# Eight attention items move into the projections, and compression's first layer takes two positions per product

### Which function is being tuned?

```python
h = _modulate(_rms_norm(x, norm1_g[l]), shift1, scale1)
proj = h @ w_in[l]
fq, fk, fv, fz, nq, kc, vc, ksl, vsl, kw, vw, gz = jnp.split(proj, split_at, axis=-1)
fq = _rms_norm(_heads(fq, FOX_HEADS), fox_q_norm[l])
fk = _rms_norm(_heads(fk, FOX_HEADS), fox_k_norm[l])
log_f = jax.nn.log_sigmoid(fz.astype(jnp.float32) + b_forget[l].astype(jnp.float32))
o_fox = _fox_attention(fq, fk, _heads(fv, FOX_HEADS), log_f)       # 8 heads, causal, with decay
nq = _rms_norm(_heads(nq, NSA_HEADS), nsa_q_norm[l])
k_cmp = _rms_norm(_compress(_heads(kc, NSA_KV_HEADS), cmp_pe_k[l], cmp_w1_k[l], cmp_w2_k[l]), cmp_k_norm[l])
v_cmp = _compress(_heads(vc, NSA_KV_HEADS), cmp_pe_v[l], cmp_w1_v[l], cmp_w2_v[l])
...                                                                # compressed, selected and window branches
mix = jnp.concatenate([o_fox, o_nsa], axis=-1) @ w_out[l]
x = x + gate1[:, None, :] * mix
h = _modulate(_rms_norm(x, norm2_g[l]), shift2, scale2)
x = x + gate2[:, None, :] * (jnp.square(jax.nn.relu(h @ w_up[l])) @ w_down[l])
```

### What was edited?

The items of the eight forgetting heads no longer run in the attention stage. Each is spread over the units of the projections from the third unit of the selected keys' block (`FOX_FROM`) on: scores one unit after its start, maximum and exponential at two, normalise and turn at three, copy at four, values at five; a new item starts every third unit. They use one buffer of each kind, where the attention stage had two. For this the projections' order is split: the forgetting heads' queries run with the value blocks, the other queries with the last blocks. Their two result banks are copied to the storage of the first two forgetting keys. The key and value storage so freed is given to the ring of weights at once when the ring grows, and it grows 8 pieces earlier. The attention stage keeps 16 items, taken group by group and branch by branch, with three steps of four compression pieces each ahead of them.

In compression's first layer, a product has two positions' windows as stationary operand (128 columns, as before) and two positions' weights as moving operand (512 wide, before one position's 256). The useful results are two blocks, rows 0 to 63 with columns 0 to 255 and rows 64 to 127 with columns 256 to 511. They are copied out, and a product with a 128x64 matrix of two stacked identities adds the halves and turns them at once. SiLU then works on 128x128 in place of 64x256. The windows of compression's values are set by DVE in place of POOL.

```diff
-    rest = [(b, u) for b in range(B_FV, B_Q) for u in units_of(b)]
-    own = [(b, u) for b in OWN for u in range(8)]
-    for i, unit in enumerate(rest):
-        out += [unit] + own[i * len(own) // len(rest):(i + 1) * len(own) // len(rest)]
+    for blocks, mine in (((B_FV, B_FV + 1), OWN[0:2]), ((B_SLC, B_WIN, B_CMP), OWN[2:4])):
+        rest = [(b, u) for b in blocks for u in units_of(b)]
+        own = [(b, u) for b in mine for u in range(8)]
+        for i, unit in enumerate(rest):
+            out += [unit] + own[i * len(own) // len(rest):(i + 1) * len(own) // len(rest)]
...
+FOX_FROM = UNIT[B_SLC, EARLY[B_SLC]]
...
-GROW = PLACE["w", UNIT_OUT]
+GROW = PLACE["w", UNIT_CMP + 8]
...
+        fqT = s.qraw[:, NSA * HD:2 * NSA * HD].rearrange("p (h t) -> p h t", h=FOX)
+        p, pT = work[:, 0:T], work[:, T:2 * T]
+        aux = work[0:ND, 2048:2048 + P].bitcast(BF16).rearrange("p (i t) -> p i t", i=2)
+        nmax, rsum, rinv = ssq[:, 0:1], ssq[:, 1:2], ssq[:, 2:4]
...
+        at = lambda n, first: (n - FOX_FROM - first) // 3 if 0 <= n - FOX_FROM - first < 3 * FOX and (n - FOX_FROM - first) % 3 == 0 else None
...
+            def read_queries(t):
+                act.wait_ge(fq_turned, t + 1)
+                nc.scalar.activation(fqT[:, 4 * t:4 * t + 4, :].rearrange("p h t -> p (h t)"), s.mb[2][:, :], ACT.Copy,
+                                     scale=s.fq_gain[:, :]).then_inc(fq_read, 1)
+
+            def fox_exp(i):
+                act.wait_ge(max_ready, i + 1)
+                if i:
+                    act.wait_ge(pt_done, i)
+                nc.scalar.activation(p, s.mb[1][:, :], ACT.Exp, bias=nmax, accum_out=rsum).then_inc(p_ready, 1)
+
+            def fox_copy(i):
+                act.wait_ge(pt_done, i + 1)
+                if i:
+                    act.wait_ge(pv_done, i)
+                nc.scalar.activation(pT, s.mb[2][:, :], ACT.Copy).then_inc(pt_ready, 1)
+
+            def keep_out(t):
+                act.wait_ge(pv_done, 4 * t + 4)
+                nc.scalar.activation(s.fkT[:, t, :], s.mb[0][:, :], ACT.Copy).then_inc(out_kept, 1)
...
+                if at(n, 2) is not None:
+                    fox_exp(at(n, 2))
+                if at(n, 4) is not None:
+                    fox_copy(at(n, 4))
+                if n - FOX_FROM in (1, 9):
+                    read_queries((1, 9).index(n - FOX_FROM))
+                if n - FOX_FROM in (16, 28):
+                    keep_out((16, 28).index(n - FOX_FROM))
...
+            def turn_queries(t):
+                pe.wait_ge(fq_normed, 4 * t + 4)
+                if t:
+                    pe.wait_ge(pt_ready, 2)
+                for h in range(4):
+                    mm = nc.tensor.transpose(s.mb[2][:, h * P:(h + 1) * P], s.qraw[:, (NSA + 4 * t + h) * HD:(NSA + 4 * t + h + 1) * HD],
+                                             s.ident)
+                mm.then_inc(fq_turned, 1)
+
+            def fox_scores(i):
+                if i == 0:
+                    pe.wait_ge(scaled, 4)
+                    pe.wait_ge(s.gates_ready, 1)
+                    pe.wait_ge(s.key_read, 8)
+                    pe.wait_ge(aux_set, 1)
+                else:
+                    pe.wait_ge(p_ready, i)
+                bank = s.mb[1]
+                nc.tensor.matmul(bank[:, :], s.ident_bf[:, :], s.mask_bf[:, :], start=True, stop=False, skip_group_check=True)
+                pe.wait_ge(aux_ready, i + 1)
+                nc.tensor.matmul(bank[:, :], aux[:, i % 2, :], s.auxR[:, :], start=False, stop=False, skip_group_check=True)
+                pe.wait_ge(fq_read, i // 4 + 1)
+                nc.tensor.matmul(bank[:, :], fqT[:, i, :], s.fkT[:, i, :], start=False, stop=True,
+                                 skip_group_check=True).then_inc(s_done, 1)
+
+            def fox_turn(i):
+                pe.wait_ge(pn_ready, i + 1)
+                if i:
+                    pe.wait_ge(pt_ready, i)
+                if i == 2:
+                    pe.wait_ge(fq_read, 2)
+                for b in range(TM):
+                    mm = nc.tensor.transpose(s.mb[2][:, b * P:(b + 1) * P], p[:, b * P:(b + 1) * P], s.ident)
+                mm.then_inc(pt_done, 1)
+
+            def fox_values(i):
+                pe.wait_ge(pt_ready, i + 1)
+                if i == 4:
+                    pe.wait_ge(out_kept, 1)
+                for b in range(TM):
+                    mm = nc.tensor.matmul(s.mb[0][:, (i % 4) * P:(i % 4 + 1) * P], s.fv[:, b, i * HD:(i + 1) * HD],
+                                          pT[:, b * P:(b + 1) * P], start=i % 4 == 0 and b == 0, stop=b == TM - 1,
+                                          skip_group_check=True)
+                mm.then_inc(pv_done, 1)
...
+                if n - FOX_FROM in (-1, 7):
+                    turn_queries((-1, 7).index(n - FOX_FROM))
+                if at(n, 3) is not None:
+                    fox_turn(at(n, 3))
+                if at(n, 5) is not None:
+                    fox_values(at(n, 5))
+                if at(n, 1) is not None:
+                    fox_scores(at(n, 1))
...
+            def fox_aux(i):
+                if i >= 2:
+                    dve.wait_ge(s_done, i - 1)
+                nc.vector.tensor_scalar(aux[:, i % 2, :], s.decay[:, 0:P], s.base[0:ND, C_M1 + i:C_M1 + i + 1],
+                                        s.base[0:ND, C_M2 + i:C_M2 + i + 1], ALU.mult, ALU.add).then_inc(aux_ready, 1)
+
+            def fox_maximum(i):
+                dve.wait_ge(s_done, i + 1)
+                if i:
+                    dve.wait_ge(p_ready, i)
+                nc.vector.tensor_reduce(nmax, s.mb[1][:, :], AX.X, ALU.max, negate=True).then_inc(max_ready, 1)
+
+            def fox_normalise(i):
+                dve.wait_ge(p_ready, i + 1)
+                nc.vector.tensor_scalar(rinv[:, 0:1], rsum, 1e-30, None, ALU.max).then_inc(r_ready, 1)
+                dve.wait_ge(r_ready, 2 * i + 1)
+                nc.vector.reciprocal(rinv[:, 1:2], rinv[:, 0:1]).then_inc(r_ready, 1)
+                dve.wait_ge(r_ready, 2 * i + 2)
+                nc.vector.tensor_scalar(p, p, rinv[:, 1:2], None, ALU.mult).then_inc(pn_ready, 1)
 
...
+                        if at(n, 3) is not None:
+                            fox_normalise(at(n, 3))
...
+                if at(n, -1) is not None:
+                    fox_aux(at(n, -1))
+                if at(n, 2) is not None:
+                    fox_maximum(at(n, 2))
...
-        ITEMS = FOX + 2 * NSA
...
+        ITEMS = 2 * NSA
+        FIRST = 3
...
-        UNITS_AT = {1: (0, 1, 2), 2: (3, 4, 5), 3: (6, 7), 4: (8, 9, 10), 5: (11, 12, 13), 6: (14, 15)}
-        SCALE_AT = range(10, 10 + POOL_EARLY - POOL_FIRST)
-        CMP_AT = {19: 0, 21: 1}
-        OUT_AT = {5: 0, 9: 1, 19: 2, 25: 3}
+        UNITS_AT = {0: (0, 1, 2, 3), 1: (4, 5, 6, 7), 2: (8, 9, 10, 11), 3: (12, 13), 4: (14, 15)}
+        SCALE_AT = range(7, 7 + POOL_EARLY - POOL_FIRST)
+        CMP_AT = {15: 0, 17: 1}
+        OUT_AT = {6: 0, 8: 1, 16: 2, FIRST + ITEMS + 2: 3}
...
+        def item(i):
+            g, br = divmod(i // 4, 2)
+            return g, br, 4 * g + i % 4
...
-            guards |= {k: (s_done, FOX) for k in FK_SLOTS}
+            guards = {k: (xb_vector, 6) for k in KCV_SLOTS}
+            guards |= {FK_SLOTS[0]: (o_lo, 2)}
             guards |= {k: (turned, TASK["keys", 3] + 1) for k in KRAW_SLOTS}
             guards |= {k: (turned, TASK["rotated", 1] + 1) for k in Q_SLOTS}
-            guards |= {k: (pv_done, FOX) for k in FV_SLOTS}
...
-                pe.wait_ge(xl, 4 * kv + min(v // 2 + v % 2, 3) + 1)
-                wh, wl = (x[:, n % HL].rearrange("p (l n) -> p l n", l=4) for x in (s.w_hi, s.w_lo))
-                for e in range(4):
-                    pos = 4 * v + e
-                    c = slice(pos * 64, pos * 64 + P)
-                    mm = three_products(nc, s.mb[1][:, 0:CMP_HID], xb_hi[:, c], xb_lo[:, c], wh[:, e, :], wl[:, e, :],
-                                        pos == 0, pos == CMP_LEN - 1)
+                pe.wait_ge(xl, 4 * kv + v // 2 + 1)
+                wh, wl = halves(s, n)
+                for e in range(2):
+                    c = slice((2 * v + e) * P, (2 * v + e + 1) * P)
+                    mm = three_products(nc, s.mb[1 - kv][:, :], xb_hi[:, c], xb_lo[:, c], wh[:, e, :], wl[:, e, :],
+                                        (v, e) == (0, 0), (v, e) == (7, 1))
                 mm.then_inc(s.unit_used, 1)
...
                 elif kind == "hidden":
+                    pe.wait_ge(fold_set, 1)
+                    pe.wait_ge(h_kept, 2 * i + 2)
+                    for c in range(2):
+                        mm = nc.tensor.matmul(bank[:, c * 64:(c + 1) * 64], both[:, c * P:(c + 1) * P], fold[:, :], start=True, stop=True)
+                elif kind == "layer2":
                     pe.wait_ge(h_vec, 3 * i + 3)
-                    for c in range(2):
```

(125 more changed lines are left out.)

203 lines of the change are left out of this document (92 added, 111 removed).

### What does the profiler show before the change?

The page is one execution under the profiler, slowest core; times in us unless marked ns, Lnnn a source line. Parts: engine busy times, 40 slices in busy tenths (PEclk is TensorE's granted clock), DMA queues, the critical chain, the costliest instruction groups (busy, mean ns, idle before and its releaser), DMA issues. The chain is left out here.

```text
span 953.7 us, 10777 instructions; the slowest of 8 cores (944.3 to 953.7 us)
## 1 busy us (share of the span) xinstructions
PE 871.4 (91%) x3806; PEld 680.5 (71%) x3816; DVE 787.6 (83%) x1053; ACT 513.3 (54%) x754; POOL 121.0 (13%) x79
## 2 busy tenths in 40 slices
PE   5888999999899999999787868899999999999997
PEld 3666788888687777778576646667677777777775
DVE  6978888888879787988888575788888888889887
ACT  5233322143443333433554656677777777777774
POOL 0000000000000000000693146210111111110000
PEclk9778788999899999999898889999999999999999
DMA  8989999999899999998355464897899999999995
GB/s 265 328 239 337 308 321 289 303 330 306 255 311 311 333 328 320 325 317 306 111 166 182 177 242 158 263 315 256 271 325 335 320 334 323 321 335 322 334 325 202
DMA packets 75174, 272.96 MB, mean 286 GB/s; under 512 B 8390, under 2 KB 9033, under 8 KB 74608
## 3 DMA queue, kind: packets, MB, share of 16 engines
q1 hardware_dynamic: 75024, 272.15, 87.8%
q0 software_dynamic: 96, 0.12, 0.0%
HBM read 271.59 MB, written 0.52 MB: 285 GB/s over the span
## 5 line engine op out<-in xcount | busy, mean ns | idle before, releaser
L333 ACT ACTIVATE w_hi<-w_raw 128x1024 fp32r<-128x1024 f32 x175 | 184.1, 1059 | 218.3 <-DMA w_raw<-in_weights 168.7
L339 DVE TENSOR_TENSOR w_lo<-w_raw,w_hi 128x1024 fp32r<-128x1024 f32 x175 | 225.0, 1298 | 71.3 <-ACT w_hi L333 68.9
L339 DVE TENSOR_TENSOR w_lo<-keys_values,w_hi 128x1024 fp32r<-128x1024 f32 x150 | 191.8, 1294 | 27.5 <-ACT w_hi L333 24.2
L333 ACT ACTIVATE w_hi<-keys_values 128x1024 fp32r<-128x1024 f32 x150 | 158.8, 1061 | 48.6 <-PE product_bank L431 48.4
L429 PE MATMUL product_bank<-w_hi,act_hi 128*128 128x512 f32 x384 | 159.8, 416 | 22.3 <-DVE w_lo L339 11.0
L349 DVE CUSTOM_DVE_ANT_0 w_raw<-w_raw,c_spread 128x1024 f32<-128x1024 f32 x145 | 172.9, 1218 | 6.0 <-DMA w_raw<-in_ada 5.8
L430 PE MATMUL product_bank<-w_lo,act_hi 128*128 128x512 f32 x384 | 157.4, 410 | 0.0
L431 PE MATMUL product_bank<-w_hi,act_lo 128*128 128x512 f32 x384 | 157.3, 410 | 0.0
L429 PE MATMUL product_bank<-w_hi,o_hi 128*128 128x512 f32 x320 | 134.0, 419 | 10.5 <-DVE w_lo L339 5.1
L431 PE MATMUL product_bank<-w_hi,o_lo 128*128 128x512 f32 x320 | 125.5, 392 | 0.0
L430 PE MATMUL product_bank<-w_lo,o_hi 128*128 128x512 f32 x320 | 125.3, 392 | 0.0
(11 more groups left out here) (255 smaller groups left out, 1197.1 us busy)
## 6 DMA issues: line engine op xcount, KB each, us to landing
w_raw<-in_weights SPq DMA_DIRECT2D x175, 512.0 KB, 7.7
keys_values<-in_weights SPq DMA_DIRECT2D x150, 512.0 KB, 11.0
w_raw<-in_ada SPq DMA_DIRECT2D x149, 512.0 KB, 7.3
keys_values<-in_ada SPq DMA_DIRECT2D x12, 512.0 KB, 6.5
front_work<-in_ada SPq DMA_DIRECT2D x9, 512.0 KB, 9.2
keys_values<-in_x SPq DMA_DIRECT2D x3, 1024.0 KB, 11.0
act_slots<-in_ada SPq DMA_DIRECT2D x6, 512.0 KB, 20.3
front_work<-in_x SPq DMA_DIRECT2D x1, 1024.0 KB, 16.4
```

The source lines that it names most:

```text
L333: nc.scalar.activation(s.w_hi[:, n % HL], s.slots[SLOT[i]], ACT.Copy).then_inc(s.w_hi_ready, 1)
L339: nc.vector.tensor_tensor(s.w_lo[:, n % HL], s.slots[SLOT[i]], s.w_hi[:, n % HL].bitcast(F32), ALU.subtract).then_inc(s.w_lo_ready, 1)
```

### What were the times without the change?

| What | Value |
| --- | --- |
| Time, median of 3 runs | 950.92 us (950.71 to 973.39) |
| The profiled execution's own time | 955.55 us |
| Its span on core 0, the slowest of 8 | 953.7 us |
| PE, DVE, ACT, POOL busy | 91%, 83%, 54%, 13% |
| HBM read over the span | 271.59 MB, 285 GB/s with the 0.52 MB written |
| First and last maximum of an item | at 462.7 and 589.2 us |
| Busy from 800 to 900 us: PE, DVE, DMA | 99.29 us, 88.63 us, all the time |

### What happened to the run time?

New time over old: 1.0232, so slower.

The change made the kernel slower: 1.0232 times the time of before, 95% interval 1.0168 to 1.0296, on a median of 950.82 us before. That it is slower is clear of the noise; whether by more than 2% is not. The changed kernel's executions without a disturbed die took 967.99, 973.38 and 974.32 us; two others, at 980.61 and 985.92 us, had one die at a lower clock and are left out, which is why the plain median, 977.0 us, lies above them.

A forecast was written before the change was run, and what follows sets the result against it. The prediction took PE, DVE and transfers to leave little room in the projections, and DVE to pace compression without the items. 28 us less in attention and 15 us more in front gave -13 us: 938 us, range 921 to 955.

The forecast's parts named there:

- 28 us less in attention: Attention stage: 20 us from compression's stretch, 4 us for the eighth item, 4 us for turned queries and factors.
- The stretch loses 20 of 60 us, since DVE sets its pace and is freed of the items: Attention, compression's sixteen units: seven items shared 60 us with them; DVE sets the pace without the items, 20 us less.
- Sixteen w_lo are 27 us, and without the items' 10 us some 40 of the 60 us remain: Compression's sixteen units on DVE: w_lo at 1.68 us each, 27 us in all; some 40 of 60 us remain.
- The wider products save 25 us of PE: Compression's first layer: six 512-wide products replace twelve 256-wide, 3.9 us becomes 2.3 us per unit, 25 us over sixteen.
- 4 us for the eighth item and 4 us for turned queries and factors: Attention stage: 4 us less for the eighth item moved out, 4 us less for the turned queries and factors.
- The projections pay 15 us: Last 120 us of projections: eight items add 20 to 29 us of PE, partly overlap, so 15 us more expected.
- The strongest way to slower: Projections: DVE, in order, waits for scores behind product units, w_lo comes late; front grows 35 us, time about 958 us.
- Out and MLP keep their length: Out and MLP stages, after attention: no change in length expected.

### Why was the prediction wrong?

The forecast was 13 us faster: 28 us less in attention, 15 us more in the projections. Measured by stage, in the mean of the cores of the two profiled executions, attention lost 7.0 us (139.6 to 132.6 us) and started 20.6 us later (at 473.1 us after, 452.5 us before). The timed kernel was 1.0232 times as long.

The main cause is that the eight items cost the projections, where PE was already nearly full (busy for 103 of the last 112 us), some 22 us, and that attention, where their work had been nearly free, gave back only 7 us. With the items left out of the changed kernel, the projections ended 21.7 us earlier, attention stayed as long (133.4 us), and the time was 0.9959 of before, against 1.0232 with them. With the items' work emptied in place in the kernel before, attention was 4.6 us shorter and the time 0.9982 (0.9939 to 1.0025) of before.

In the following, "the stretch" is the time of the sixteen weight pieces of compression's first layer, and w_lo is DVE's low part of a weight piece.

- *The stretch loses 20 of 60 us, since DVE sets its pace and is freed of the items.* This step failed, and with it most of the 28 us. The stretch took 53.0 us before and 58.6 us after. Before, the items filled waits: POOL rotated queries and keys without a pause from 465 to 509 us and, in between, set the windows that later pieces needed. That chain went on unchanged when the items were emptied: the stretch still took 51.5 us, and PE's waits for w_lo grew from 5.5 to 11.8 us on one core. The forecast took the items' 10 us of DVE for time that the stretch would give back. It did not look at POOL, which was busy 9.6 to 9.9 of 10 us from 468 to 498 us and slowed DVE: with most of POOL's rotation left out of the kernel before, the stretch took 43.9 us.
- *Sixteen w_lo are 27 us, and without the items' 10 us some 40 of the 60 us remain.* The w_lo were sized well: fifteen took 25.7 us after. The rest of the sum does not close, for 60 less 10 is 50, and it leaves out a term: DVE also took over four window operations from POOL, 7.4 us (3.94 and 3.42 us for two pairs). With no items between the groups of pieces, PE stood behind these two pairs for 7.55 and 5.8 us. Handing these windows back to POOL took only 2.3 us off the stretch, for POOL's work then slowed w_lo to 1.9 and 2.1 us and delayed the keys.
- *The wider products save 25 us of PE.* This was wrong in size: at full clock six of them take 1.4 us per piece, and so did the twelve narrow ones. The recorded durations, 327 and 389 ns, overlap and are no pace. By itself, compression's new first layer gave 1.0017 (0.999 to 1.0044).
- *4 us for the eighth item and 4 us for turned queries and factors.* The start of the stage was 5.6 us shorter (9.4 to 3.8 us), and what follows the stretch, now with 14 items in place of 17, 7.1 us. The two, 12.7 us, are more than the 8 forecast; the longer stretch took 5.6 us of it again, and 7.0 us are all that attention gave back.
- *The projections pay 15 us.* The direction and mechanism were right, the size too small: the forecast hoped that part of PE's recorded busy time was overlap that items could use, and it was not. From the same weight piece to the start of attention the projections took 23.5 us more with the items than without them, and PE was busy for 21.2 us more (124.6 less 103.4 us, mean of the cores).
- *The strongest way to slower: low parts come late behind DVE's waits for scores.* It did not happen so. PE's recorded waits in the projections were 7.0 us in four waits for the scaled probabilities and 1.4 us for a w_lo; the products themselves filled the time.
- *Out and MLP keep their length.* This held, within 1 us in the mean of the cores.

PE's granted clock in the stretch was 0.90 before and 0.73 after on one core, and could be taken for the cause: six products took 2.56 us in its slow parts, where starts lie 0.43 us apart, and 1.4 us in the fast ones. Idle products in the holes raised the clock to 0.84 on the same core; the stretch was 2.2 us shorter, and the time stayed at 1.0216 (1.019 to 1.0242) of before. So the low clock followed at least in part from the holes, and it explains at most a part of the slower kernel.

Two things are not settled. The 5.6 us by which the stretch grew are not shared out: handing back the windows gave 2.3 us and filling the holes 2.2 us, but the two were not run together. And the timed difference, some 22 us, exceeds the 12.4 us between the two profiled executions.

### What carries over to other kernels?

Work that fills another chain's waits is nearly free, so before moving it, empty it in place: that shows what the work itself costs there (here 4.6 us of the stage). It is no upper bound, for the waits and the order of the emptied work stay; the move took these along too and gave back 7.0 us, the other parts of the change included. At the new place it costs its full length on the engine that is full there (here some 22 us). Look at every engine of the old stage, also one with a small share of the whole: POOL was busy 13% of the span and 96% and more where it mattered. Take the pace of products from the distance of their starts, not from their recorded durations.

### What did the runs show of the hardware?

POOL's elementwise work slows DVE's. A w_lo (a subtraction of 128x1024 elements on DVE), which reads two operands from SBUF, takes 1.22 us in the projections, where POOL is idle, and up to 2.29 us beside POOL's rotation; with the rotation cut to two elements of each half it is back at 1.22 us. The maximum of an item's scores, which reads one operand from PSUM, takes 0.68 us in both places. The Trainium skill, page "SBUF — State Buffer", section "Who interferes with whom", says that a DVE instruction with two SBUF inputs contends with a GpSimd instruction that reads SBUF; the trace agrees, with 1.22 against up to 2.29 us. Cutting the rotation took 12.2 us off the changed kernel's stretch of sixteen weight pieces and 9.1 us off the old one's; in the old kernel it also let POOL set its windows sooner, so not all of the 9.1 us need be the faster DVE.
